# Folding a 512-point Fourier mixing into two halves, and moving one modulation sum

### What is the reference?

```python
def adaln_params(cond, w_mod, b_mod):
    m = jax.nn.silu(cond) @ w_mod + b_mod          # 1024 -> 6 x 1024
    return [t[..., None, :] for t in jnp.split(m, N_MOD, axis=-1)]

def fourier_mix(u, w_f):                           # u: 512 tokens x 512 columns
    b, n, _ = u.shape
    g = u.astype(jnp.float32).reshape(b, n, FOURIER_GROUPS, FOURIER_GD)   # 4 groups of 128
    f = jnp.fft.fft2(g, axes=(1, 3), norm='ortho').real
    out = jnp.einsum('bngi,gij->bngj', f, w_f.astype(jnp.float32))
    return out.reshape(b, n, D_FOURIER).astype(u.dtype)

def rglru_bidirectional(xr_lat, xr_ctx, ...):
    # for each of two directions: gates (sigmoids of block-diagonal products),
    # a = exp(..), drive = sqrt(..) * (i * xc), scan of the context, scan of the latents
```

### What was edited?

The tokens n and 512-n have the same cosine and opposite sines. VectorE adds and subtracts them ahead of the first product (`f_fold`), so that it and the second product each sum over 256 rows: an even part with the cosines and an odd part with the sines. Token 256, which has no partner, takes the empty row 0 of the odd part. ScalarE copies the upper half of the tokens out of PSUM first. The eighth modulation sum, `z_chunk(7)`, moves from ahead of the fold to behind the first scans, and `z_chunk(6)` to behind the small chain for `nsp`. TensorE's second gates wait in addition for the copies of `Y`. The loads on SyncE are unchanged but for the size of `dft` and one semaphore count.

```diff
@@ -87,9 +87,11 @@
     put("part", (p // M)[:, None])
     put("token", np.stack([np.tile(p[:, None], (1, TL)), np.tile(P * np.arange(TL) - OUT_OF_RANGE, (P, 1))], 2).reshape(P, 2 * TL))
     n = serpentine_order()
-    ang = 2 * np.pi * ((n[:, None] * n[None]) % NL) / NL
-    dft = np.stack([np.cos(ang), np.sin(ang)]) / np.sqrt(NL)
-    return c, dft.astype(np.float32)
+    half = n[0:NL // 2]
+    ang = 2 * np.pi * ((half[:, None] * n[None]) % NL) / NL
+    dft = np.stack([np.cos(ang), np.sin(ang)])
+    dft[1, 0] = 1 - 2 * (n % 2)
+    return c, (dft / np.sqrt(NL)).astype(np.float32)
 
 
 def build(nc, x, ctx, w_mod, b_mod, w_in, w_fourier, rg_w_a, rg_w_x, w_out, w_router, b_router,
@@ -150,9 +152,10 @@
         bc = at("bc", [P, 4, D], ZX)
         mod_rows = at("mod_rows", [2, 2 * D], ZB)
 
-        fT = at("fT", [P, GT, NL], SLOT[5])
-        dft_sb = at("dft_sb", [P, 2, TL, NL], SLOT[4])
-        Y = at("Y", [P, TL, 2, DF], ZA)
+        fold = [at("f_even", [P, GT, NL // 2], SLOT[5]), at("f_odd", [P, GT, NL // 2], SLOT[5] + 4 * KB)]
+        upper = at("f_upper", [P, GT, NL // 2], SLOT[5] + 8 * KB)
+        dft_sb = at("dft_sb", [P, 2, TL // 2, NL], SLOT[4])
+        Y = at("Y", [P, 2, TL // 2, DF], ZA)
 
         catF = [at("catF_hi", [P, GT, NL], SLOT[5], F32R), at("catF_lo", [P, GT, NL], ZB, F32R)]
 
@@ -282,7 +285,7 @@
             pool_step csil_ready mod_done mod_copied mod_turned bc_zero t_done t_by_act t_by_dve mean_in
             root_in mean_ffn film_ready edges_zero wbd_zero bf_ready ssq_in xs_ready hl_by_act hl_by_dve
             hc_hi hc_t hc_lo hl_t win_hi_ready win_lo_ready mm_done mm_copied xr_done xr_copied conv_done
-            gr_done gelu_done f_done f_copied gate_mm sig_done z_ready z_done bc_ready y_done y_copied
+            gr_done gelu_done f_done f_upper f_copied gate_mm sig_done z_ready z_done bc_ready y_done y_copied
             dft_done cf_copied ssf_done sp_ready ix_ready a_ready th_ready q_ready w_ready root_ready
             rg_ready sqr_ready ssr_done mean_heads root_heads rsf_ready cf_lo catR_hi_ready catR_lo_ready
             wo_hi_ready wo_lo_ready pf_done pf_copied pr_done pr_read x2_ready ssq_ffn rt_ffn h_scaled
@@ -375,7 +378,7 @@
             sp.wait_ge(S["f_done"], GT)
             load(dft_sb[:, 0, :, :], dft[0].rearrange("(m p) n -> p m n", p=P), "ld_wf")
             load(dft_sb[:, 1, :, :], dft[1].rearrange("(m p) n -> p m n", p=P), "ld_wf")
-            sp.wait_ge(S["y_done"], TL)
+            sp.wait_ge(S["y_done"], 4)
             load(gnf[:, :], g_norm_ffn.partition_broadcast(P), "ld_gnf")
             sp.wait_ge(S["dft_done"], GT)
             load(xl[:, :, :], rows(x), "ld_x")
@@ -600,6 +603,9 @@
 
             act.wait_ge(S["sp_ready"], 1)
             A(sp_t[:, 2, :], sp_t[:, 1, :], ACT.Exp, scale=-1.0).then_inc(S["sp_ready"], 1)
+            for g in range(GT):
+                act.wait_ge(S["f_done"], g + 1)
+                A(upper[:, g, :], ps[:, 4 + g, NL // 2:], ACT.Copy).then_inc(S["f_upper"], 1)
             for d in range(2):
 
                 for t in range(RT):
@@ -831,8 +837,7 @@
                 V.scalar_tensor_tensor(xc[:, t, NC:], X[:, 3 + LAT0:3 + LAT0 + NL], w[3], cv[:, LAT0:LAT0 + NL], ALU.mult, ALU.add
                                        ).then_inc(S["conv_done"], 1)
                 dve.wait_ge(S["conv_done"], t + 1)
-            for i in range(RT + 1, 8):
-                z_chunk(i)
+            z_chunk(RT + 1)
 
             dve.wait_ge(S["sp_ready"], 2)
             e_, s_, s2, q_ = sp_t[:, 2, :], sp_t[:, 3, :], sp_t[:, 4, :], sp_t[:, 5, :]
@@ -848,16 +853,29 @@
             link(V.scalar_tensor_tensor(q_, q_, 2.0, s_, ALU.mult, ALU.add))
             V.tensor_scalar(nsp[:, 0, :], q_, -RG_C, None, ALU.mult)
             V.tensor_scalar(nsp[:, 1, :], q_, RG_C, None, ALU.mult).then_inc(S["sp_ready"], 1)
-            def f_copy(g):
-
-                dve.wait_ge(S["f_done"], g + 1)
-                V.tensor_copy(fT[:, g, :], ps[:, 4 + g, :]).then_inc(S["f_copied"], 1)
-
-            def y_copy(m):
-                dve.wait_ge(S["y_done"], m + 1)
-                v = pair(2 + m % 2).rearrange("p (g s j) -> p g s j", g=GT, s=2)
-                for s in range(2):
-                    last = V.tensor_copy(Y[:, m, s, :].rearrange("p (g j) -> p g j", g=GT), v[:, :, s, :])
+            z_chunk(RT + 2)
+
+            def f_fold(g0, g1):
+
+                dve.wait_ge(S["f_upper"], g1)
+                f = ps[:, 4 + g0:4 + g1, :].rearrange("p g (r s) -> p g r s", s=GRID_W)
+                u = upper[:, g0:g1, :].rearrange("p g (r s) -> p g r s", s=GRID_W)
+                last = GRID_W - 1
+                for s, op in enumerate((ALU.add, ALU.subtract)):
+                    o = fold[s][:, g0:g1, :].rearrange("p g (r s) -> p g r s", s=GRID_W)
+                    V.tensor_tensor(o[:, :, 0::2, 1:], f[:, :, 0:4:2, 1:], u[:, :, 3::-2, 0:last], op)
+                    V.tensor_tensor(o[:, :, 1::2, 0:last], f[:, :, 1:4:2, 0:last], u[:, :, 2::-2, 1:], op)
+                    V.tensor_tensor(o[:, :, 1::2, last], f[:, :, 1:4:2, last], u[:, :, 3::-2, last], op)
+                    V.tensor_tensor(o[:, :, 2, 0], f[:, :, 2, 0], u[:, :, 2, 0], op)
+                V.tensor_copy(fold[0][:, g0:g1, 0], f[:, :, 0, 0])
+                V.memset(fold[1][:, g0:g1, 0], 0.0).then_inc(S["f_copied"], 1)
+
+            def y_copy(i):
+                dve.wait_ge(S["y_done"], i + 1)
+                last = V.tensor_copy(Y[:, i // 2, i % 2, :], ps[:, 4 + i, :])
+                if i == 2:
+                    link(last)
+                    last = V.tensor_copy(Y[0:1, 1, 0, :], ps[0:1, 2, :])
                 last.then_inc(S["y_copied"], 1)
 
             def ix(d):
@@ -891,13 +909,14 @@
                         link(V.tensor_tensor_scan(u[:, 0:NC][:, ::-1], a[:, 0:NC][:, ::-1], u[:, 0:NC][:, ::-1], 0.0, ALU.mult, ALU.add))
                         link(V.tensor_tensor_scan(u[:, NC:][:, ::-1], a[:, NC:][:, ::-1], u[:, NC:][:, ::-1], u[:, 0:1], ALU.mult, ALU.add))
 
-            for g in range(GT):
-                f_copy(g)
+            f_fold(0, 3)
+            f_fold(3, 4)
             ix(0)
-            for m in range(TL):
-                y_copy(m)
+            for i in range(4):
+                y_copy(i)
             drive(0)
             scan(0)
+            z_chunk(7)
             ix(1)
             drive(1)
 
@@ -1220,6 +1239,8 @@
                             pe.wait_ge(S["xr_copied"], RT)
                         if n >= 2:
                             pe.wait_ge(S["sig_done"], n - 1)
+                        if n == 2 * RT:
+                            pe.wait_ge(S["y_copied"], 4)
                         v = pair(n % 2)
                         MMUL(v[:, NC:2 * NC], wbd[:, a, RT * d + t, :], xc[:, t, 0:NC], start=True, stop=True)
                         MMUL(v[:, 2 * NC:], wbd[:, a, RT * d + t, :], xc[:, t, NC:], start=True, stop=True).then_inc(S["gate_mm"], 1)
@@ -1231,21 +1252,23 @@
                 MMUL(ps[:, 2 + i % 2, :], ones, bc[:, i // 2, (i % 2) * CH:(i % 2 + 1) * CH], start=True, stop=True).then_inc(S["z_done"], 1)
 
             gates(0)
-            pe.wait_ge(S["f_copied"], GT)
-            for m in range(TL):
-                if m >= 2:
-                    pe.wait_ge(S["y_copied"], m - 1)
-                for g in range(GT):
-                    last = MMUL(pair(2 + m % 2)[:, g * 2 * P:(g + 1) * 2 * P], fT[:, g, m * P:(m + 1) * P],
-                                MM[:, g, :, :].rearrange("p s j -> p (s j)"), start=True, stop=True)
-                last.then_inc(S["y_done"], 1)
-            pe.wait_ge(S["y_copied"], TL)
+            pe.wait_ge(S["f_copied"], 2)
+            pe.wait_ge(S["sig_done"], 2 * RT)
+            for s in range(2):
+                for m in range(TL // 2):
+                    for g in range(GT):
+                        last = MMUL(ps[:, 4 + 2 * s + m, g * P:(g + 1) * P], fold[s][:, g, m * P:(m + 1) * P], MM[:, g, s, :],
+                                    start=True, stop=True)
+                        if s and m == 0:
+                            last = MMUL(ps[0:1, 2, g * P:(g + 1) * P], upper[:, g, 0:1], MM[:, g, 0, :], start=True, stop=True)
+                    last.then_inc(S["y_done"], 1)
+            pe.wait_ge(S["y_copied"], 4)
             pe.wait_ge(S["ld_wf"], 48)
             for g in range(GT):
-                for m in range(TL):
-                    for s in range(2):
-                        last = MMUL(ps[:, 4 + g, :], Y[:, m, s, g * P:(g + 1) * P], dft_sb[:, s, m, :],
-                                    start=(m == 0 and s == 0), stop=(m == TL - 1 and s == 1))
+                for s in range(2):
+                    for m in range(TL // 2):
+                        last = MMUL(ps[:, 4 + g, :], Y[:, s, m, g * P:(g + 1) * P], dft_sb[:, s, m, :],
+                                    start=(m == 0 and s == 0), stop=(m == 1 and s == 1))
                 last.then_inc(S["dft_done"], 1)
```

### What does the profiler show before the change?

One profiled execution on the slowest core, in us unless ns is written; L12 is line 12 of the kernel. 1 busy time (PEld: TensorE's weight loads), 2 busy tenths in 40 slices (PEclk: granted clock), 3 DMA queues, 4 the chain that ended last, 5 costly groups with the idle time before them and its releaser, 6 DMA issues.

```text
span 1612.6 us, 20560 instructions
## 1 busy us (share of the span) xinstructions
PE 1365.4 (85%) x6257; PEld 529.9 (33%) x6258; DVE 468.3 (29%) x1065; ACT 320.3 (20%) x539; POOL 226.8 (14%) x156
## 2 busy tenths in 40 slices
PE   4798988599999999778777888999987777998792
PEld 2586467333333333222222222323322222332230
DVE  3998696521121121111111111211211111112114
ACT  3434641211111111111111111111111111111112
POOL 1730253001001101001000000011010000110011
PEclk9899998699999999999999999999999999999996
DMA  9747025559876679999999997987999999169984
GB/s 379 241 170 261 14 105 172 220 172 383 296 259 215 214 260 384 388 387 389 383 383 385 388 383 266 379 308 264 379 382 385 383 379 357 20 236 379 362 301 160
DMA packets 207170, 474.59 MB, mean 294 GB/s; under 512 B 18418, under 2 KB 18930, under 8 KB 206129
## 3 DMA queue, kind: packets, MB, share of 16 engines
q1 hardware_dynamic: 196322, 455.23, 76.2%
q0 software_dynamic: 10832, 19.16, 5.6%
HBM read 463.05 MB, written 18.35 MB: 299 GB/s over the span
## 4 chain that ended last, share of the span: by engine, by line
PE 39%; SPq 29%; DMA 16%; DVE 10%; issue 5%; ACT 1%; POOL 0%; POOLq 0%; DVEq 0%
SPq L304 23%; PE ps L1370 19%; PE ps L1382 11%; DMA ring<-in_w_gate_up 8%; DMA ring<-in_w_down 4%; SPq L307 4%; DVE bc L813 3%; DMA wm<-in_w_mod 2%; PE ps L1359 2%; PE ps L1348 1%; PE ps L1392 1%; PE ps L1247 1%; DMA y_rows<-osb,idx_c 1%; DMA xg<-h_rows,idx_n 1%; DVE cv L829 1%
## 5 line engine op out<-in xcount | busy, mean ns | idle before, releaser
L1370 PE MATMUL ps<-ring,xT 128*64 128x512 f32 x2880 | 668.0, 604 | 130.4 <-DMA ring<-in_w_gate_up 130.2
L1370 PEld LDWEIGHTS ps<-ring,xT 128*64 128x64 f32 x2880 | 189.6, 137 | 537.4 <-issue 303.2
L1382 PE MATMUL ps<-ring,aT 128*64 128x512 f32 x1440 | 347.0, 605 | 16.9 <-DMA ring<-in_w_down 16.6
L1078 DVE TENSOR_SCALAR gb<-ps 128x256 f32<-128x256 f32 x90 | 38.2, 425 | 990.4 <-PE ps L1370 990.4
L519 POOL DMA_INDIRECT y_rows<-osb,idx_c x46 | 72.3, 1572 | 741.0 <-ACT osb L702 720.1
L706 ACT ACTIVATE sg<-gb 128x256 f32<-128x256 f32 x90 | 37.5, 417 | 560.2 <-DVE gb L1078 560.2
L1382 PEld LDWEIGHTS ps<-ring,aT 128*64 128x64 f32 x1440 | 88.6, 136 | 179.4 <-issue 120.9
L506 POOL DMA_INDIRECT xg<-h_rows,idx_n x46 | 45.2, 982 | 443.6 <-DVE idx_n L989 443.6
L699 ACT ACTIVATE aT<-ps 128x256 f32<-128x256 f32 x90 | 34.5, 383 | 311.0 <-PE ps L1392 308.1
L702 ACT ACTIVATE osb<-ps,gate_c 128x512 f32<-128x512 f32 x46 | 31.6, 687 | 141.5 <-PE ps L1382 141.0
L717 ACT ACT_TABLE_LOAD x45 | 57.7, 1283 | 0.8
(11 more groups left out here) (255 smaller groups left out, 1098.7 us busy)
## 6 DMA issues: line engine op xcount, KB each, us to landing
ring<-in_w_gate_up SPq DMA_DIRECT2D x512, 512.0 KB, 11.8
ring<-in_w_down SPq DMA_DIRECT2D x128, 1024.0 KB, 16.0
wm<-in_w_mod SPq DMA_DIRECT2D x4, 2048.0 KB, 21.5
wm_a<-in_w_mod SPq DMA_DIRECT2D x4, 2048.0 KB, 8.6
wm_b<-in_w_mod SPq DMA_DIRECT2D x4, 2048.0 KB, 8.7
win<-in_w_in SPq DMA_DIRECT2D x3, 2048.0 KB, 20.2
x_in<-in_x SPq DMA_DIRECT2D x1, 2048.0 KB, 10.4
wo_f<-in_w_out SPq DMA_DIRECT2D x1, 2048.0 KB, 7.6
```

Source lines behind the costliest of these rows:

```text
L1370: last = MMUL(ps[M * j:M * (j + 1), h, :].rearrange("m (g n) -> m g n", g=2), xT[:, k, :], ring[:, c, k % CK, :, j * GW:(j + 1) * GW], sta ...
L1382: last = MMUL(ps[M * y:M * (y + 1), 2, :], aT[:, h, i, M * j:M * (j + 1)], ring[:, c, k % CK, y, :], start=False, stop=(h == 1 and k == 3))
```

### How long did it take before?

| | |
|---|---|
| median of 3 runs | 1614.81 us (1610.81 to 1616.01) |
| profiled execution, its own time | 1614.48 us |
| its span | 1612.6 us |
| TensorE products busy | 1365.4 us (85%) |
| VectorE busy | 468.3 us (29%) |
| ScalarE busy | 320.3 us (20%) |
| GpSimd busy | 226.8 us (14%) |

### What was predicted before the run?

The prediction took a serial chain through VectorE, TensorE and ScalarE as the bound; with the matrices late, gates come 19.3 us later, plus 2 us slow start: 1614.8 + 21.3, predicted 1636 us, between 1629 and 1643.

### Faster or slower?

Change in run time: +1.4%.

The changed kernel takes 1635.09 us, the median of 4 runs (1633.96 to 1636.46), against 1613.24 us of the kernel before in the same rounds (median of 4, 1610.81 to 1616.01). The ratio is 1.0135, with a 95% interval from 1.0115 to 1.0156: slower by about 22 us. The profiled execution took 1636.46 us, with a span of 1634.4 us.

The account below looks back on a forecast made before the run.

Parts of the forecast that it names:

- The folds and the copies end earlier, so that the drive starts near 155.5 us and the first scans end near 173.4: First product and its copies end near 155.5 us instead of 163.6; VectorE's first scans near 173.4 instead of 181.5.
- The folds cost about 5 us: Folds added on VectorE ahead of the first Fourier product, estimated at 5 us.
- The eighth sum ends near 179.7, and the matrices land near 190, 2 MB of output weights ahead of them: SyncE's queue: after the eighth sum, about 179.7 us, output weights need 7.6 us, matrices 2.7 more, landing near 190.
- The second product starts 26.3 us later, and its first half is 7.0 us shorter: TensorE: second Fourier product starts near 190 us instead of 163.7, 7.0 shorter; direction two's gates come about 19.3 later.
- A slow start of TensorE adds 2 us: Second product on TensorE: after some 35 us idle, a lower granted clock was expected to add 2 us.
- Nothing later absorbs the delay: Expert loop: its loads and products begin behind the delayed chain, so the whole 21.3 us stays in the time.
- The sum: 1614.8 + 21.3: Whole kernel: base of 1614.8 us plus 21.3, from gates about 19.3 us later and 2 us for the slow start.
- If the matrices were in time, about 1600 us: the product 8 us earlier and 7 us shorter: Strongest opposite case, at the second product: queue delivers the matrices in time; about 1600 us; faster by over 0.3%: 0.05.

### Why was the prediction right, and where its terms were off?

The prediction was 1636 us (1629 to 1643), slower; the kernel took 1635.09 us. The main cause of the loss is a load that was not changed: the cosine and sine matrices of the second Fourier product stand in SyncE's program behind the load of the second half of the output weights, and that load waits for all eight modulation sums. The change put the eighth sum behind the first scans, so this wait ended at 179.26 us instead of 146.96, and TensorE stood idle for 35.6 us. With only these loads reordered, the matrices ahead of the output weights, and the folds and the moved sum kept, the kernel took 1604.8 us, 30.3 less than the changed kernel and 9.4 less than the 1614.23 us of before.

- *The folds and the copies end earlier, so that the drive starts near 155.5 us and the first scans end near 173.4.* Right: the drive started at 155.04, the last scan ended at 172.93. With the sums moved and no fold it started at 155.01, so beside the moved sum the folds added nothing here; with the eighth sum put back and the folds kept it started at 159.95, 3.6 earlier than before.
- *The folds cost about 5 us.* Too much: they ran from 141.97 to 145.37, 3.4 us. This moved nothing, because the first product then waited 1.08 us for ScalarE's last sigmoid and not for the folds.
- *The eighth sum ends near 179.7, and the matrices land near 190, 2 MB of output weights ahead of them.* Right: 179.24 and 189.6 (180.22 plus 9.38). With the matrices put ahead of this 2 MB load, and both still behind the wait for the eighth sum, the matrices landed after 3.8 us instead of 9.0 (median of their two loads) and the kernel took 1628.36 us. So the transfer ahead of them was worth 6.7 us, and the wait for the sum 23.6, the larger part of the 30.3. The Trainium skill, "DMA: Bandwidth & Descriptors", section "Queues, rings and completion order", says that on each DMA engine the descriptors of one issuing engine's ring are consumed in ring order; these two landing times agree with it.
- *The second product starts 26.3 us later, and its first half is 7.0 us shorter.* The start moved by 26.04. The second half of this product, behind the gates, took 7.03 us, so the halving itself is right. The first half took 9.88.
- *A slow start of TensorE adds 2 us.* Too little: 9.88 less 7.03 is 2.85. After the pause of 35.6 us the granted clock was 0.50 from 183 to 193 us, the 1.2 GHz level, and 0.72, a mean over both levels, from 189.7 to 199.7; the weight loads of this product came 0.85 us apart up to 195.0 and 0.43 us apart later. The Trainium skill, "TensorE: Matmul & The Clock Gate", Part 1, says that the throttled 1.2 GHz is the idle state and that activity releases it; this trace agrees.
- *Nothing later absorbs the delay.* Nearly: the gates of direction two came 21.92 us later (26.04 for the start, less 4.12 for the first half that took 9.88 instead of 14.00), the cast of the output weights behind the second drive still 21.92 (226.30 against 204.38), VectorE's first sum behind the second half of the output projection 20.96 (274.04 against 253.08), the first expert product 20.74 (336.33 against 315.59). So about 1.2 us was given back, most of it before that sum; by what is open. The span grew by 21.8 us in all (1634.4 against 1612.6), so the delay grew by about 1 us again in the expert loop, less than the runs of one kernel differ.
- *The sum: 1614.8 + 21.3.* The added part came out at 21.85 us, the base at 1613.24. That the forecast lies within 1 us of the time is in part luck: the one term was 0.5 us too small, the other 1.6 too large.
- *If the matrices were in time, about 1600 us: the product 8 us earlier and 7 us shorter.* The kernel with the matrices issued first took 1604.8. TensorE's part came out: the gates began 17.65 us earlier than before (159.89 against 177.54), 15.4 without the 2.25 by which the projections of that execution ended earlier. Two waits that this sum leaves out took back 4.2 and 1.8 us. ScalarE's first sigmoid of direction two waits for the end of VectorE's first drive; so TensorE stood 2.23 us in front of the third gate product, and the granted clock was 0.67 in the 5.2 us behind it: the last sigmoid ended only 13.46 us earlier (175.50 against 188.96). Then VectorE held the second drive: the eighth sum ended at 176.99 us, and the four products of sigmoid and input behind it took 6.10 us, where the same four took 3.56 in the first direction; this drive ended 11.7 us earlier (192.65 against 204.34). GpSimd's squares ran beside the slow four (177.82 to 182.19); that these made them slow was not tried.

Two more edits show the parts on their own. With the two sums moved and no fold, the kernel took 1643.71 us, 29.5 more than before: the move makes the whole loss. With the folds kept and the eighth sum put back ahead of them, it took 1608.35 us, 5.9 less than before: the folds gain.

The trace of the kernel before showed it already: the issue of the load at 146.96 us stood 0.02 us behind the end of the eighth sum at 146.94. A wait that costs nothing before shows in the timeline only as two times that agree.

### What carries over to other kernels?

Before moving a piece of work, list everything that waits for its semaphore, and for each load among these, everything that stands behind it in the same issuing queue; work that nothing urgent reads can still hold an urgent load back. Set the order of a queue by when the data is needed and its buffer is free: here two loads put ahead of a wait turned 22 us lost into 9 us gained. Before counting a gain, look for the next wait that it runs into: here a sigmoid's wait, which had 4 us of slack in the kernel before, took back 4 of 15 us. When a halved product comes out slower, look first at what it waited for, then at its length.

### What did the runs show of the hardware that was not expected?

The price of TensorE's start at the lower clock varied between kernels with pauses of like length, each read in one profiled execution: 2.85 us after 35.6 us in the changed kernel (9.88 against 7.03), 2.2 us after 30.0 us with the matrices ahead of the 2 MB load (9.20 against 7.03), and 1.5 us after 38.7 us with the sums moved and no fold (15.49 against 14.00 in the kernel before). The longest of these pauses had the smallest price. A pause of only 2.23 us in front of the third gate product was followed by a loss of 1.8 us, twice: with the matrices issued first (three gate steps in 5.67 us instead of 3.87) and with the eighth sum put back (two in 4.37 instead of 2.58). So the price can't be read from the length of the pause.
